# The index dots of the prompt in the second projection job, and all selection rounds before the attention stage

## The chip, the cores and the metric

The kernel runs on one core of a Trainium2 chip. Its engines work at the same time and wait for each other by semaphores: TensorE (PE in the profile; PEld is its weight load), VectorE (DVE), ScalarE (ACT), GpSimd (POOL) and SyncE (SP), which here only starts DMAs. The metric is the time of one execution on the device in microseconds (us), as a median of several runs.

## The reference

One decoding step of one layer with two attention mixers (NSA and DSA), for a prompt of 512 tokens and for 8 sequences of 4 new tokens each ("the samples", 256 cached tokens in two pages of 128 behind each). Only the DSA mixer's choice of keys is touched by the change. The prompt's part of it:

```
dots  = einsum('bthd,bsd->bths', idx_q, idx_k) * IDX_DIM ** -0.5        # 4 heads of 64
score = einsum('bths,bth->bts', relu(dots), idx_w) * IDX_HEADS ** -0.5
score = where(causal, score, NEG)
_, sel = top_k(score, 128)                                             # per token
# softmax attention over the selected keys only
```

The first block of 128 tokens has no more than 128 keys, so nothing is chosen there; the blocks t = 1, 2 and 3 choose 128 keys of 256, 384 and 512.

## The kernel before, in words

**Stages.** A first stretch makes the modulation and the normalised input. Then come six projection jobs (`T_JOBS`), each a matrix product of all tokens with some 256 to 512 columns of the input weights: the index job, key/values of NSA, queries of NSA, queries of DSA, window keys, keys of DSA. After them 51 attention units (`UNITS`), then gates, up projections and the output.

**A projection job.** Its weights come in two DMAs, and are used in four pieces. Each piece is split into a high half (ScalarE, L1552) and a low half (GpSimd L845 in these jobs), and every product is made of three matmuls (L935 to L937). Four tiles of 128 tokens are accumulated in PSUM banks 0 to 3, the samples' tile in bank 4 (L1069). When the job ends, ScalarE and VectorE read the tiles; VectorE multiplies by the rotary tables (L1939 to L1941), GpSimd adds the two products (L871). A tile of the next job waits until VectorE has read the tile in its bank. ScalarE splits the next job's first piece ahead of its reads of the tiles.

**Helper operations.** `_plan_aux` (L77) lists small pieces of work, `AUX`, each with a job from 1 to 5, a kind, a number and the engine that reads its result ("a" ScalarE, "v" VectorE). TensorE does those of a job after the first of its four pieces, in the order of the list, in PSUM banks 5 to 7 in turn; a bank must have been read before it is written again three entries later. The kinds that matter here: `qi`, `ki`, `si` transpose the index queries and keys out of the first job's tiles; `ikT` (0 to 3) transposes the samples' cached index keys; `dots` (t, h) is one head's product for block t (TensorE L1231, ScalarE's Relu into one of two buffers L1650, VectorE's weighted sum into `score` L1958); `sdots` and `ssum` are the same for the samples; `q`, `qs`, `k`, `kn` transpose queries and keys; `raw`, `hid`, `ck`, `cvp`, `cvs` belong to the compressed keys and values.

**SyncE's queue.** All weights are started by SyncE in the order of `LOADS`, each after the one before in its slot has been used. Cached pages are copied in between: sixteen page copies for the index keys, and sixteen each for the two halves of the compressed branch. All three go into the same tile `cached`, so the second set waits until the index keys have been transposed out of it, counted by the position of the last such entry in `AUX`:

```
sp.wait_ge(aux_done, AUX_AT[("ikT", 3) if step == 1 else ("raw", (0, 3))] + 1)     # L724
```

The second set stands directly ahead of the first weights of the fourth job (`CACHED_BEFORE`, entry ("w", 3, 0)); the page number of each copy is loaded into a register first (L715), and a wait of the queue ahead of a copy stands at that line in the trace.

**Selection.** One round takes the eight largest of a row with a maximum instruction and replaces them by a marker (L2003, L2004); sixteen rounds take 128. A mask at the end turns what is left into NEG and the marker into zero (L2013). `rounds(t, n)` does n rounds for block t. Before, block 1 is done in the third job, block 2 in the fourth and fifth, block 3 in the fifth and sixth, and its last four rounds and all three masks are single VectorE operations between the attention units (`SELECT_AT`, `select_step`, L2027 and L2029). The units that need the scores are the DSA units at the end of the attention stage, from the 35th on.

Of the kernel before, what the change touches and what calls it, by code (L numbers as in the profile page):

```python
# [13 lines left out]
P = 128  # L14
D = 1024
KT = D // P
SEQ = 512
# [29 lines left out]
TAKEN = -3e38  # L47
# [29 lines left out]
def _plan_aux():  # L77
    aux = []

    def add(at, kind, n, e):  # L80
        aux.append((at, kind, n, e))

    def queries(at, which, pairs):
        for j in pairs:
            add(at, "q", (which, j), "av"[j % 2])

    for kind, n, e in (("mod", (4, 0), "a"), ("qi", 0, "a"), ("modT", (4, 0), "v"), ("qi", 1, "v"), ("ki", 0, "a"),
                       ("si", 0, "v")):
        add(1, kind, n, e)
    for kind, n, e in (("cmpT", 0, "v"), ("cmpT", 1, "a"), ("k", SLC, "a"), ("kn", SLC, "v"), ("ikT", 0, "a"),  # L90
                       ("ikT", 1, "v"), ("ikT", 2, "a"), ("ikT", 3, "v")):
        add(2, kind, n, e)
    for t in (1, 2, 3):
        for h in range(4):
            add(2, "dots", (t, h), "a")
            if (t, h) == (1, 1):
                add(2, "sdots", 0, "a")
    add(2, "ssum", 0, "v")
    queries(3, PLAIN, range(4))
    add(3, "qs", PLAIN, "v")  # L100
    queries(3, ROT, range(2))
    for n in range(4):
        add(3, "raw", (0, n), "av"[n % 2])
    queries(3, ROT, range(2, 4))
    for kind, n, e in (("qs", ROT, "v"), ("hid", 0, "a"), ("mod", (4, 1), "a"), ("ck", 0, "v"), ("modT", (4, 1), "v")):
        add(3, kind, n, e)
    queries(4, DSAQ, range(2))
    for n in range(4):
        add(4, "raw", (1, n), "av"[n % 2])
    queries(4, DSAQ, range(2, 4))  # L110
    for kind, n, e in (("qs", DSAQ, "v"), ("hid", 1, "a"), ("mod", (5, 0), "a"), ("cvp", 0, "v"), ("cvs", 0, "a"),
                       ("cvs", 1, "v"), ("modT", (5, 0), "v")):
        add(4, kind, n, e)
    for kind, n, e in (("mod", (5, 1), "a"), ("selx", 0, "a"), ("selx", 1, "a"), ("modT", (5, 1), "v"),
                       ("grow", 0, "v"), ("grow", 1, "v"), ("k", WIN, "a"), ("kn", WIN, "v")):
        add(5, kind, n, e)
    return aux
# [225 lines left out]
def build(nc, a, o):  # L343
    ctx = ExitStack()
    with ctx:
# [31 lines left out]
        top8 = sb("top8", [P, 8])  # L377
# [1420 lines left out]
        def _(dve):  # L1798
# [3 lines left out]
            def tell(s):  # L1802
                told[id(s)] = told.get(id(s), 0) + 1
                latest[:] = [s, told[id(s)]]
                return s, 1
# [137 lines left out]
            def aux(slot):  # L1943
                for i, (at, kind, n, e) in enumerate(AUX):
# [34 lines left out]
                    if kind == "ck":  # L1979
                        rounds(2, 8)  # L1980
                    elif kind == "cvp":
                        rounds(2, 4)
                        rounds(3, 4)
                    dve.wait_ge(aux_done, i + 1)
                    if kind == "ssum":
                        tt(scoreS[:, :], src[0:NS, 0:NKS], tb("midx", NS), ALU.add).then_inc(*tell(aux_dve))
# [19 lines left out]
            def rounds(t, count):  # L2006
                for _ in range(count):
                    take_top(score[:, t - 1, 0:P * (t + 1)], P)

            def mask_rest(row):  # L2010

                own()
                return ts(row, row, 0.99 * TAKEN, NEG, ALU.is_gt, ALU.mult)  # L2013

            SELECT_AT = tuple(range(7, 29, 2))

            def select_step(n):

                own()
                row = score[:, 2, 0:SEQ]
                if n >= 8:
                    t = n - 7
                    mask_rest(score[:, t - 1, 0:P * (t + 1)]).then_inc(*tell(dve_step))
                elif n % 2 == 0:
                    dve.max(top8[:, :], row).then_inc(*tell(dve_step))  # L2027
                else:
                    dve.match_replace(out=row, in_to_replace=top8[:, :], in_values=row, imm_value=TAKEN)\  # L2029
                        .then_inc(*tell(dve_step))  # L2030

            def select_samples():
                dve.wait_ge(aux_dve, sum(x[3] == "v" for x in AUX[:AUX_AT[("ssum", 0)] + 1]))
# [8 lines left out]

            for job in range(G0):
                aux(job)
                if job == 2:
                    rounds(1, 16)
                elif job == 3:
                    select_samples()
                    rounds(2, 4)
                elif job > 3:  # L2050
                    rounds(3, 4)
                read_tiles(job)
            dve.wait_ge(t_act, act_tiles(J_WIN, 3))

# [110 lines left out]

            for i in range(len(UNITS) + LAG + 4):
                if i in SELECT_AT:
                    select_step(SELECT_AT.index(i))
                if i < len(UNITS):
                    mask_max(i)  # L2170
                if 0 <= i - LAG < len(UNITS):
                    copy_turned(i - LAG)
                if 0 <= i - 1 < len(UNITS):
                    gate_over_sum(i - 1)
                for w, u in LAST_OF.items():
                    if u == i - LAG - 4 and w in SAMPLE_OWNERS:
                        copy_samples(w)
                for w, u in LAST_OF.items():
                    if u == i - LAG - 2:
                        copy_out(w)  # L2180
# [109 lines left out]
```

## Time and profile before

| what | value |
|---|---|
| median of 3 runs | 618.58 us (617.23 to 623.91) |
| profiled execution | 616.9 us, span 615.1 us |
| TensorE busy | 585.8 us, 95% of the span |
| VectorE busy | 337.8 us, 55% |
| ScalarE busy | 247.6 us, 40% |
| GpSimd busy | 151.4 us, 25% |
| mean granted TensorE clock | 0.993 |

The span runs from the first to the last instruction; the time around it is the 1.8 us between the two numbers. An engine is idle while it waits; the trace names in brackets how long it was idle before an instruction and which engine's instruction, or which DMA, ended that. The granted clock of TensorE is a share of 2.4 GHz.

### The profile page before, as it was taken

The numbers are of one execution on the slowest core, as the hardware profiler recorded it, in microseconds if no ns is written. First come the engines' busy times: TensorE is split into PE (matmuls) and PEld (weight loads), VectorE is DVE, ScalarE is ACT, GpSimd is POOL, SyncE is SP. The second block draws the span as 40 slices with busy tenths as digits, with TensorE's granted clock in tenths as the row PEclk, the third lists the DMA queues.
The fourth block names the chain that finished last, engine by engine and source line by source line (L and its number), as shares of the span: only waits on it lengthen the run. The fifth ranks groups of instructions, "written<-read, shape, count | busy, mean of one in ns | idle before, by whom it ended". The sixth has DMA issues, their size and how long they took to land.

```text
span 615.1 us, 12161 instructions
## 1 busy us (share of the span) xinstructions
PE 585.8 (95%) x4630; PEld 481.0 (78%) x4630; DVE 337.8 (55%) x847; ACT 247.6 (40%) x549; POOL 151.4 (25%) x196
## 2 busy tenths in 40 slices
PE   4999999998999999989999999999999999999995
PEld 1487776765776887766766769999999999998784
DVE  0454025968978556878766654442322633227873
ACT  6232245143131345656567545343222232223443
POOL 1226350360350445643644430000000000000130
PEclk9899999999899999999999999999999999999999
DMA  9991731421452264001301207229332242434003
GB/s 305 385 343 26 289 128 39 143 67 52 131 156 73 71 174 139 2 1 44 95 3 52 87 4 189 84 69 267 119 69 76 87 113 69 100 108 137 1 30 117
DMA packets 52426, 68.37 MB, mean 111 GB/s; under 512 B 5089, under 2 KB 34969, under 8 KB 52208
## 3 DMA queue, kind: packets, MB, share of 16 engines
q1 hardware_dynamic: 49744, 56.85, 30.4%
q10 hardware_dynamic: 1808, 6.31, 3.0%
q0 software_dynamic: 816, 4.43, 1.8%
q8 instruction: 37, 0.61, 0.4%
q14 instruction: 21, 0.17, 0.1%
HBM read 62.99 MB, written 6.66 MB: 113 GB/s over the span
## 4 chain that ended last, share of the span: by engine, by line
PE 85%; DVE 9%; issue 3%; ACT 2%; DMA 1%; POOL 0%; SPq 0%; DVEq 0%; ACTq 0%
PE psum L1162 29%; PE psum L935 8%; PE psum L937 7%; PE psum L936 7%; PE psum L1424 5%; PE psum L1392 4%; PE psum L1347 4%; PE psum L1262 3%; PE psum L1069 2%; PE psum L961 2%; DVE psum L2080 2%; PE psum L950 1%; DVE score L2004 1%; DVE top L2003 1%; DVE rT L1999 1%
## 5 line engine op out<-in xcount | busy, mean ns | idle before, releaser
L1552 ACT ACTIVATE w_hi<-stage 128x1024 fp32r<-128x1024 f32 (+2 forms) x56 | 56.1, 1002 | 159.8 <-PE psum L1162 94.0
L1894 DVE TENSOR_TENSOR w_lo<-stage,w_hi 128x1024 fp32r<-128x1024 f32 x34 | 41.7, 1225 | 111.2 <-ACT w_hi L1552 108.0
L1162 PE MATMUL psum<-hT_hi,w_hi 128*128 128x272 f32 x368 | 76.4, 289 | 0.6 <-DVE w_lo L1894 0.6
L1162 PE MATMUL psum<-hT_lo,w_hi 128*128 128x272 f32 x368 | 76.2, 288 | 0.0
L1162 PE MATMUL psum<-hT_hi,w_lo 128*128 128x272 f32 x368 | 75.9, 288 | 0.0
L845 POOL TENSOR_TENSOR w_lo<-stage,w_hi 128x1024 fp32r<-128x1024 f32 (+2 forms) x22 | 44.2, 2008 | 107.9 <-ACT w_hi L1552 107.9
L935 PE MATMUL psum<-w_hi,hT_hi 128*128 128x512 f32 (+3 forms) x192 | 69.4, 361 | 0.7 <-issue 0.5
L936 PE MATMUL psum<-w_hi,hT_lo 128*128 128x512 f32 (+3 forms) x192 | 66.8, 348 | 0.0
L937 PE MATMUL psum<-w_lo,hT_hi 128*128 128x512 f32 (+3 forms) x192 | 66.7, 347 | 0.0
L926 POOL TENSOR_TENSOR y<-y,final_g 128x512 f32<-128x512 f32 (+1 forms) x5 | 7.8, 1588 | 217.2 <-ACT merged L1782 217.2
L1162 PEld LDWEIGHTS psum<-hT_hi,w_hi 128*128 128x128 f32 x368 | 57.8, 188 | 1.1 <-DVE w_lo L1894 1.1
L1162 PEld LDWEIGHTS psum<-hT_hi,w_lo 128*128 128x128 f32 x368 | 57.8, 189 | 0.0
L1162 PEld LDWEIGHTS psum<-hT_lo,w_hi 128*128 128x128 f32 x368 | 57.5, 189 | 0.0
L1725 ACT ACTIVATE prob<-psum,softmax_stats 128x384 f32<-128x384 f32 (+2 forms) x96 | 49.3, 526 | 10.9 <-DVE softmax_stats L2080 10.6
L935 PEld LDWEIGHTS psum<-w_hi,hT_hi 128*128 128x128 f32 x192 | 36.4, 190 | 11.2 <-issue 3.1
L906 POOL TENSOR_SCALAR prob<-prob,softmax_stats,gates 128x384 f32<-128x384 f32 (+2 forms) x64 | 38.5, 615 | 17.4 <-DVE softmax_stats L2127 17.4
L2080 DVE CUSTOM_DVE_ANT_0 psum<-psum,tab 128x128 f32<-128x128 f32 (+5 forms) x78 | 34.3, 486 | 11.0 <-PE psum L1347 6.7
L937 PEld LDWEIGHTS psum<-w_lo,hT_hi 128*128 128x128 f32 x192 | 36.6, 190 | 4.5
L936 PEld LDWEIGHTS psum<-w_hi,hT_lo 128*128 128x128 f32 x192 | 36.6, 190 | 3.8
L1392 PE MATMUL psum<-tab,prob 128*128 128x128 f32 x240 | 32.9, 278 | 3.4 <-DVE probT L2137 3.2
L1392 PEld LDWEIGHTS psum<-tab,prob 128*128 128x128 f32 x240 | 26.4, 142 | 11.3 <-DVE probT L2137 4.2
L1424 PE MATMUL psum<-probT,v_slc_win_dsa 128*64 128x128 f32 x480 | 33.3, 279 | 0.0
(346 smaller groups left out, 1122.0 us busy)
## 6 DMA issues: line engine op xcount, KB each, us to landing
stage<-in_w_in SPq DMA_DIRECT2D x14, 1024.0 KB, 5.3
stage<-in_w_ada SPq DMA_DIRECT2D x8, 1024.0 KB, 10.2
stage<-in_w_in SPq DMA_DIRECT2D x10, 512.0 KB, 5.3
staging<-in_x_prompt ACTq DMA_DIRECT2D x4, 512.0 KB, 5.7
cached<-in_cache_nsa_kv SPq DMA_DIRECT2D x32, 64.0 KB, 2.3
stage<-in_cache_nsa_kv SPq DMA_DIRECT2D x16, 128.0 KB, 2.1
stage<-in_state_nsa_win_kv SPq DMA_DIRECT2D x2, 1024.0 KB, 7.2
stage<-in_cache_dsa_kv SPq DMA_DIRECT2D x16, 128.0 KB, 2.1
```

Of the source, the lines that this page charges most:

```text
L845: last = pool.tensor_tensor(dst, src, hi.bitcast(F32), ALU.subtract)
L906: last = pool.tensor_scalar(x, x, s[:, 8 + m * g + k:9 + m * g + k], 1.0 if br == DSA else gates[:, t, at:at + 1], ALU.mult, ALU.mult)
L935: mm(out, left[0], right[0], start=first, stop=False, skip_group_check=True)
L936: mm(out, left[1], right[0], start=False, stop=False, skip_group_check=True)
L937: return mm(out, left[0], right[1], start=False, stop=last, skip_group_check=True)
L1162: last = mm(out[:, h, :], left[w][:, k, P * x:P * x + P], halves(mov[m])[:, h, :], start=(k == 0 and w + m == 0), stop=(k == tiles - 1 and ...
L1392: last = pe.transpose(bank[4 + g][:, P * n:P * n + P], src[:, g, P * n:P * n + P], ident)
L1424: last = mm(out[64 * g:64 * g + 64, P * t:P * t + P], V[br][:, n, HD * g:HD * g + HD], pt[:, g, c0 + P * n:c0 + P * n + P], start=(first a ...
L1552: last = A(dst, src, ACT.Copy)
L1725: x = A(prob[:, i % 4, g, c0:c0 + n], src[g][:, c0:c0 + n], ACT.Exp, bias=s[:, at:at + 1], scale=-1.0, accum_out=s[:, 4 + at:5 + at])
L1894: last = tt(dst, src, hi.bitcast(F32), ALU.subtract)
L2080: return dve.tensor_tensor_reduce(out=x, in0=x, in1=mask, scale=-SCALE, scalar=-TAKEN, op0=ALU.add, op1=ALU.min, accum_out=s[:, at:at + 1])
```

## The change

All twelve `dots` of the prompt move from the third job's helper operations to the end of the second job's, ahead of the transposes of the cached index keys. The samples' dots (`sdots`) stay in the third job, now behind `ikT`; their sum (`ssum`) goes into the fourth, behind the four plain queries. The selection rounds are dealt out anew: block 1 has 6 rounds in the second and 10 in the third job; block 2 has 4 in the third, 8 with `ck` and 4 in the fourth; block 3 has 6 with `cvp`, 5 in the fifth and 5 in the sixth job. Between the attention units only the three masks are left, at the units 7, 12 and 17.

```
@@ _plan_aux
                        ("si", 0, "v")):
         add(1, kind, n, e)
+    for t in (1, 2, 3):
+        for h in range(4):
+            add(1, "dots", (t, h), "a")
     for kind, n, e in (("cmpT", 0, "v"), ("cmpT", 1, "a"), ("k", SLC, "a"), ("kn", SLC, "v"), ("ikT", 0, "a"),
                        ("ikT", 1, "v"), ("ikT", 2, "a"), ("ikT", 3, "v")):
         add(2, kind, n, e)
-    for t in (1, 2, 3):
-        for h in range(4):
-            add(2, "dots", (t, h), "a")
-            if (t, h) == (1, 1):
-                add(2, "sdots", 0, "a")
-    add(2, "ssum", 0, "v")
+    add(2, "sdots", 0, "a")
     queries(3, PLAIN, range(4))
+    add(3, "ssum", 0, "v")
@@ aux, on VectorE
                     if kind == "ck":
                         rounds(2, 8)
                     elif kind == "cvp":
-                        rounds(2, 4)
-                        rounds(3, 4)
+                        rounds(3, 6)
@@ the steps between the attention units
-            SELECT_AT = tuple(range(7, 29, 2))
+            SELECT_AT = (7, 12, 17)
-            def select_step(n):
+            def select_step(t):
                 own()
-                row = score[:, 2, 0:SEQ]
-                if n >= 8:
-                    t = n - 7
-                    mask_rest(score[:, t - 1, 0:P * (t + 1)]).then_inc(*tell(dve_step))
-                elif n % 2 == 0:
-                    dve.max(top8[:, :], row).then_inc(*tell(dve_step))
-                else:
-                    dve.match_replace(out=row, in_to_replace=top8[:, :], in_values=row, imm_value=TAKEN)\
-                        .then_inc(*tell(dve_step))
+                mask_rest(score[:, t - 1, 0:P * (t + 1)]).then_inc(*tell(dve_step))
@@ the projection jobs, on VectorE
                 aux(job)
-                if job == 2:
-                    rounds(1, 16)
+                if job == 1:
+                    rounds(1, 6)
+                elif job == 2:
+                    rounds(1, 10)
+                    rounds(2, 4)
                 elif job == 3:
                     select_samples()
                     rounds(2, 4)
                 elif job > 3:
-                    rounds(3, 4)
+                    rounds(3, 5)
                 read_tiles(job)
```

In the code the jobs are counted from 0: `add(1, ...)` and `job == 1` are the second job.

## Rows read from the trace of the kernel before

**Rows 1.** First part of the page: busy us, share of the span, instructions.
```profile
PE 585.8 (95%) x4630; PEld 481.0 (78%) x4630; DVE 337.8 (55%) x847; ACT 247.6 (40%) x549; POOL 151.4 (25%) x196
```

**Rows 2.** Timeline of TensorE, third job's helpers to the fourth's: start, length, instruction, [idle].
```profile
94.41 1.13 PE L1231 MATMUL psum<-kz_idx,qT_idx 128*128 128x256 f32 x4
95.47 3.72 PE L1221 MATMUL psum<-rT,qT_dsa 64*128 64x256 f32 x16
...
99.25 7.14 PE L1231 MATMUL psum<-kz_idx,qT_idx 128*128 128x256 f32 x20
106.33 0.67 PE L1226 MATMUL psum<-relu_dots_sample,tab 128*32 128x288 f32 x2
...
125.51 1.08 PE L1069 MATMUL psum<-stage,h_samples 128*32 128x128 f32 x32 [0.40 <-POOL w_lo L845]
...
132.86 2.00 PE L1175 MATMUL psum<-tab,staging 128*128 128x128 f32 x16
```

**Rows 3.** Waits of SyncE's queue: line, released by, us in total, times, longest.
```profile
SPq L715 <- PE psum L1215: 19.8, 1, 19.8
```

**Rows 4.** Timeline of SyncE's DMA issues.
```profile
95.16 21.05 SPq L733 DMA_DIRECT2D cached<-in_cache_nsa_kv  x16
116.30 0.53 SPq L790 DMA_DIRECT2D stage<-in_w_in  x1
...
225.12 8.17 SPq L809 DMA_DIRECT2D stage<-in_cache_nsa_kv  x8
```

**Rows 5.** Timelines of ScalarE, GpSimd and VectorE at the third job's end.
```profile
121.92 1.06 ACT L1552 ACTIVATE w_hi<-stage 128x1024 fp32r<-128x1024 f32 x1 [7.97 <-DMA stage<-in_w_in]
...
123.06 2.40 POOL L845 TENSOR_TENSOR w_lo<-stage,w_hi 128x1024 fp32r<-128x1024 f32 x1 [6.64 <-ACT w_hi L1552]
...
124.52 0.29 DVE L1939 TENSOR_TENSOR staging<-psum,tab 128x128 f32<-128x128 f32 x1 [0.23 <-DVE score L2004]
```

**Rows 6.** Timelines of TensorE, ScalarE and VectorE in the second job.
```profile
64.60 0.21 PE L1200 MATMUL psum<-tab,staging 32*64 32x32 f32 x1
...
64.66 1.19 ACT L1662 ACTIVATE kz_idx<-psum 64x512 f32<-64x512 f32 x2 [1.51 <-PE psum L1175]
...
79.92 0.28 DVE L1939 TENSOR_TENSOR staging<-psum,tab 32x128 f32<-32x128 f32 x1 [14.32 <-ACT v_slc_win_dsa L1585]
```

**Rows 7.** Timeline of VectorE: sums of the dots in the third job.
```profile
100.54 1.10 DVE L1958 SCALAR_TENSOR_TENSOR score<-relu_dots,idx_w,score 128x256 f32<-128x256 f32 x2 [0.25 <-ACT relu_dots L1650]
...
105.67 2.52 DVE L1958 SCALAR_TENSOR_TENSOR score<-relu_dots,idx_w,score 128x512 f32<-128x512 f32 x3
```

**Rows 8.** Timeline of VectorE: its first tile of the fifth and sixth job.
```profile
209.81 0.28 DVE L1939 TENSOR_TENSOR staging<-psum,tab 32x128 f32<-32x128 f32 x1 [4.31 <-ACT gates L1592]
...
228.32 0.28 DVE L1939 TENSOR_TENSOR staging<-psum,tab 32x128 f32<-32x128 f32 x1 [2.83 <-ACT v_slc_win_dsa L1590]
```

**Rows 9.** Stretches: length, busy us of PE, PEld, DVE, ACT, POOL; granted clock; DMA.
```profile
152.00:153.00 1.00, 0.01 (x2) 0.00 (x0) 0.73 (x3) 0.99 (x2) 0.00 (x0) 1.00 0.72 115
...
155.60:159.00 3.40, 3.40 (x10) 2.66 (x9) 3.17 (x11) 1.06 (x1) 1.64 (x1) 0.50 0.75 232
...
267.50:269.40 1.90, 0.01 (x1) 0.00 (x0) 1.90 (x11) 1.79 (x10) 1.57 (x4) 1.00 0.00 0
608.40:612.90 4.50, 0.00 (x0) 0.00 (x0) 2.22 (x4) 1.74 (x4) 0.00 (x0) 1.00 0.08 29
613.00:615.00 2.00, 0.00 (x0) 0.00 (x0) 0.00 (x0) 0.00 (x0) 0.00 (x0) 0.50 0.55 206
```

**Rows 10.** Timelines of VectorE and GpSimd: a replacement, two masks, a split beside one.
```profile
266.92 0.68 DVE L2029 MATCH_REPLACE8 score<-top,score 128x512 f32<-128x512 f32 x1
...
297.74 0.41 DVE L2013 TENSOR_SCALAR score<-score 128x384 f32<-128x384 f32 x1
...
164.56 1.45 DVE L2013 TENSOR_SCALAR score_sample<-score_sample 32x288 f32<-32x288 f32 x1
...
163.44 2.41 POOL L845 TENSOR_TENSOR w_lo<-stage,w_hi 128x1024 fp32r<-128x1024 f32 x1 [3.70 <-ACT w_hi L1552]
```

More of the change, by code:

```diff
@@ L2167, in _ @@
                 if i in SELECT_AT:
-                    select_step(SELECT_AT.index(i))
+                    select_step(SELECT_AT.index(i) + 1)
                 if i < len(UNITS):
```

## The prediction, made before the result was known

> **What bounds the kernel now.** I read the page's first part, then the waits, then the timeline of each engine around the moved work. The first part shows TensorE busy in 585.8 of 615.1 us [rows 1]: time can only be won or lost where TensorE stands still, or where the change gives it more to do. So the question for every moved piece is not how long it takes, but what TensorE finds ready afterwards.
>
> The tightest such place in the first six jobs is the seam between the third and the fourth job. TensorE starts the fourth job at 125.51 after only 0.40 us of idle time, released by the low half of that job's first weights on GpSimd [rows 2]. Followed back: GpSimd made it from 123.06 to 125.46, ScalarE its high half from 121.92 to 122.98, and ScalarE had waited 7.97 us for the weights' DMA [rows 5]. That DMA is issued at 116.30 by SyncE, straight behind sixteen page copies that take 95.16 to 116.21, 1.32 us each [rows 4]. And SyncE had stood 19.8 us at L715, the first page's register load, released by TensorE's L1215 [rows 3]: that is the wait of L724 for the last transpose of the cached index keys (ikT 3). TensorE turns from these transposes to the dots at 94.41 [rows 2]. So a chain of 31.1 us runs from ikT 3 (94.4) to the fourth job's first matmul (125.5), nearly all of it SyncE, DMA, ScalarE and GpSimd, and it ends 0.4 us after TensorE runs out of work. The reader is to see that anything put on TensorE ahead of ikT 3 delays the fourth job one for one; the same work behind ikT 3, where it is now, is covered by the chain.
>
> **The change part by part.** *The twelve dots.* Before, they follow ikT 3: 95.47 - 94.41 = 1.06 us, then, behind the samples' dots, 106.33 - 99.25 = 7.08 us [rows 2], 8.1 in all. After, the same 8.1 stand in the second job, ahead of ikT 3. There they also bring a wait: the first dot needs the index keys' copies on ScalarE, which run from 64.66 to 65.85, while TensorE's last matmul of that group ends at 64.81 [rows 6]: 1.04 us, which before was covered by the job's next quarter. VectorE's sums of the dots set nearly the same pace (1.10 us for two of 256 columns, 2.52 for three of 512 [rows 7], about 8.9 for twelve), and the last sums lie behind the last dot. ikT 3 therefore comes 8.1 + 1.04, say 9.2 us later; bounds 7.7 (no wait, a little less stall than before) and 10.0 (the pace of the sums in full).
>
> *SyncE's queue.* Nothing else in it changes. Behind that wait stand the sixteen copies, the fourth job's first weights and its compression weights; the latter are needed only behind the fourth job's first helpers (132.86 [rows 2]). I keep 1.32 us a page, as in the one stretch of the same copies into the same tile, so the first weights land 9.2 us later. Behind ScalarE's wait for them stand its reads of the third job's tiles, behind these VectorE's rotary products, and behind GpSimd's low half its rotary sums; all start 9.2 us later too. TensorE would begin the fourth job at 125.5 + 9.2 = 134.7. **+9.2.**
>
> *What TensorE saves in the third job* does not shorten this. It loses the 8.1 us of dots and the 0.6 of the samples' sum (106.33 [rows 2]), and the samples' dots no longer have two dots in front of them while the last ikT copy is made (+0.9 at most). TensorE runs out at 125.1 + 9.2 - 7.8 = 126.5 and idles some 8.2 us instead of 0.4. This idle time is inside the 9.2, not on top.
>
> *Selection rounds.* In the second job six rounds follow the sums, in VectorE's idle stretch of 14.32 us before 79.92 [rows 6]. A round is a maximum and a replacement; of 512 columns the latter takes 0.68 [rows 10], a round about 1.5, one of 256 columns less. Sums of 8.9 and six rounds of at most 9 are 18 us, in a stretch that is now 14.3 + 9.2 = 23.5 long: covered. If not, the second job's rotary products would be late, and the third job's first tiles with them. In the third job ten rounds and four take the place of sixteen; VectorE came from them only at 124.52, 1.5 us after ScalarE had done with the weights [rows 5]; now they end inside TensorE's idle time. So the fourth job's first four tiles are no longer paced by VectorE: they took (132.86 - 126.59) / 4 = 1.57 us each, the third job's last twelve (125.11 - 107.00 - 1.0 for the samples between) / 12 = 1.42 [rows 2]. That is **-0.6**; bounds 0 and -0.7. The extra round in the fifth and the sixth job, 1.5 us each, goes into idle stretches of 4.31 and 2.83 us [rows 8]: nothing; without that cover up to 1.5 each.
>
> *The samples' sum in the fourth job.* 0.6 us on TensorE and one addition on VectorE (0.4 by the mask of 384 columns [rows 10]), in a group where both wait for each other's copies. **+0.6**, bounds 0 and 1.0.
>
> *The clock.* Idle time of 8 us has another price. The gap before 269.4 (1.9 us, TensorE busy 0.01) left the granted clock at 1.00; after the last matmul it stood at 1.00 for 4.5 us more and was then at 0.50, the 1.2 GHz level; and behind idle time at 152 it was 0.50 from 155.6 to 159.0, with the engine busy throughout: half of 3.4 us, 1.7, were lost there [rows 9]. A gap of 8.2 is longer than the 4.5, so I expect the fourth job to begin at the low level and to lose as much: **+1.7**. Bounds 0 and 3.4.
> The Trainium skill, "TensorE: Matmul & The Clock Gate", section "HAM oscillation — how this bites in real kernels", says that a wait for a DMA between two groups of matmuls lets the clock fall, so that the second group starts cold. The row of the end agrees with that; by the row of the short gap alone the sum would be 1.7 lower.
>
> *The attention units.* Four maxima and four replacements, each of about 0.68, leave VectorE; the three masks come earlier. TensorE feels it only where VectorE ends its idle time: from 267.5 to 269.4, with VectorE busy throughout [rows 9]. There a replacement goes (266.92 to 267.60 [rows 10]) and the mask of 384 columns comes in (0.41): **-0.3**, bounds 0 and -0.8. The first mask takes the place of a maximum, and is no longer by that row. A mask is not always short: one of 32x288 took 1.45 and ended at 166.01, 0.16 after a GpSimd operation that had begun before it; one of 128x384 took 0.41 [rows 10].
> The Trainium skill, "SBUF — State Buffer", section "Who interferes with whom", makes GpSimd and such a VectorE operation hold a shared port in turn. With the long price for the mask in the critical place the term would be +0.7 instead of -0.3.
>
> **The sum:** 9.2 - 0.6 + 0.6 + 1.7 - 0.3 = +10.6 on the profiled execution's 616.9 us (span 615.1): 627.5. The median of the three runs, 618.58, is 1.7 above the profiled one, their lowest 617.23 is 0.3 above; I go by the profiled one, since the runs' own scatter is upward.
>
> **The rivals.**
> 1. *The page copies go faster when they start later.* Eight page copies of the later attention stage took 8.17 us, 1.02 each [rows 4]. At that price sixteen save 4.8: 622.7. For it: nothing else loads then. Against it: these copies have another shape, and the sixteen were issued at an even pace.
> 2. *Not slower: the weights still come in time.* The place is the wait of L724 and the queue behind it. If the chain from ikT 3 to the weights had 8 us of slack, TensorE would carry only its two new waits (1.0 and 0.9) less the idle 0.4, the 0.6 of the tiles and the 0.3 in the attention: +0.6, 617.5; with the stretch at 0.50 from 155.6 gone too, 615.8. The point from which it decides: a page copy must cost no more than 1.32 - 8/16 = 0.82 us. No stretch shows that; the waits put 0.40 us of slack on the wrong side already.
> 3. *Slower still.* The sums pace the dots in full (+0.8), the clock loses two stretches (+1.7), and the masks meet GpSimd (+1.0): up to 631.0.
> That the dots are not really moved ahead of ikT can't be: the list of the helper operations is taken in order by every engine, and SyncE counts the same list.
>
> **How the numbers follow.** The forecast (625 to 629.5, by the bounds of its small terms) has 0.70, rival 1 0.09, rival 2 0.07, rival 3 beyond the forecast 0.14. The time is the likeliest, 627.5. The range runs from 621.5 (takes in rival 1) to 631; outside lie rival 2 and the tail of rival 3, together below 0.2. About 1% is what a measurement of this kernel can tell from no change, so slower means above 624.8: 0.70 and 0.14 less 0.06 for the low end of the forecast, 0.78. Within 1%: rival 1, most of rival 2 and those 0.06, 0.18. Faster: 0.04.
>
> **What would show it.** Right: SyncE's sixteen copies begin near 104 instead of 95; ScalarE's high half of the fourth job's first weights is released by a DMA near 131; TensorE idle about 8 us before it, released by GpSimd's low half; a stretch at 0.50 right after. Wrong: copies at about 0.8 us each, or TensorE idle below 2 us at that seam, or dots in the second job that take over 11 us with their wait. In the attention stage the gap near 268 (shifted) should shrink by a few tenths only. The prediction fails if the fourth job's first weights wait for something other than the page copies.

## The result and the profile after

| | before | changed |
|---|---|---|
| median of 6 runs each, same chip | 619.22 us (617.23 to 623.91) | 627.81 us (626.39 to 629.45) |
| profiled execution | 616.9 us, span 615.1 | 629.06 us, span 627.3 |
| mean granted TensorE clock | 0.993 | 0.977 |

The ratio is 1.0128, with a 95% interval of 1.009 to 1.0167: slower by 1.3%. Ratios, here and below, are estimated from the single runs, leave out those that lie over 1.5% above the fastest of their kernel (three of run 7's twelve, one of run 11's), and so are not the quotients of the medians shown. The forecast was 627.5.

The line numbers of the changed kernel are mostly one lower than before. First part of its page (compare [rows 1]):

```profile
PE 589.4 (94%) x4630; PEld 485.7 (77%) x4630; DVE 336.6 (54%) x847; ACT 247.6 (39%) x549; POOL 151.5 (24%) x196
```

TensorE has the same 4630 matmuls, which take 3.6 us more, and its span is 12.2 us longer. The 3.6 us go with the lower clock shown below; the other 8.6 us are waiting. Timeline of TensorE (start, length, instruction, idle time before it and what ended it); it answers to [rows 2, 6]:

```profile
65.43 0.21 PE L1199 MATMUL psum<-tab,staging 32*64 32x32 f32 x1
66.83 9.49 PE L1230 MATMUL psum<-kz_idx,qT_idx 128*128 128x256 f32 x24 [1.18 <-ACT kz_idx L1661]
...
103.59 2.13 PE L1214 MATMUL psum<-tab,cached 128*64 128x128 f32 x16
...
106.69 3.69 PE L1220 MATMUL psum<-rT,qT_dsa 64*128 64x256 f32 x16 [0.96 <-DVE rT L1997]
...
136.03 1.94 PE L1068 MATMUL psum<-stage,h_samples 128*32 128x128 f32 x32 [7.39 <-POOL w_lo L844]
...
145.23 2.00 PE L1174 MATMUL psum<-tab,staging 128*128 128x128 f32 x16
147.16 0.67 PE L1225 MATMUL psum<-relu_dots_sample,tab 128*32 128x288 f32 x2
```

Read it against the kernel before, line by line. The second job's helpers end 0.83 us later (65.43 against 64.60), ahead of the change; in the fourteen profiled executions of this document that row starts between 64.23 and 66.86, so this is scatter of the start-up. The dots then come 1.18 us after the transposes and take 9.49 us. The first tile of the fourth job stands 10.52 us later (136.03 against 125.51), with 7.39 us of idle time instead of 0.40, ended by the same instruction as before, GpSimd's low half. The samples' dots wait 0.96 us for the last ikT copy (106.69), as the prediction had it (0.9 at most); TensorE runs out of work later by that, and the idle time at the seam is shorter. SyncE's wait for ikT 3, its longest at L714, and its DMA issues, which answer to [rows 3, 4]:

```profile
SPq L714 <- PE psum L1214: 19.8, 1, 19.8
```

```profile
106.47 20.51 SPq L732 DMA_DIRECT2D cached<-in_cache_nsa_kv  x16
127.09 0.54 SPq L789 DMA_DIRECT2D stage<-in_w_in  x1
127.84 0.81 SPq L797 DMA_DIRECT2D stage<-in_cmp_w  x1
```

The copies begin 11.31 us later and keep their pace (20.51 / 16 = 1.28 us a page, 1.32 before), and the weights are issued straight behind them. ScalarE, GpSimd and VectorE at the seam, which answer to [rows 5]:

```profile
132.50 1.06 ACT L1551 ACTIVATE w_hi<-stage 128x1024 fp32r<-128x1024 f32 x1 [15.03 <-DMA stage<-in_w_in]
...
133.63 2.35 POOL L844 TENSOR_TENSOR w_lo<-stage,w_hi 128x1024 fp32r<-128x1024 f32 x1 [13.69 <-ACT w_hi L1551]
...
134.27 0.29 DVE L1938 TENSOR_TENSOR staging<-psum,tab 128x128 f32<-128x128 f32 x1 [8.05 <-ACT staging L1586]
```

Here the reader sees that VectorE had been idle for 8.05 us as well: its rounds were over, so nothing but the weights' DMA holds the seam. The granted clock around it, and at three other places (columns as in [rows 9]):

```profile
66.80:70.00 3.20, 3.17 (x8) 2.60 (x9) 0.97 (x2) 0.92 (x3) 0.00 (x0) 0.52 0.60 248
128.70:131.00 2.30, 0.00 (x0) 0.00 (x0) 0.00 (x0) 0.00 (x0) 0.00 (x0) 1.00 0.94 324
131.00:136.00 5.00, 0.00 (x0) 0.00 (x0) 1.53 (x6) 3.12 (x5) 2.37 (x2) 0.53 0.85 261
136.03:141.20 5.17, 5.17 (x40) 4.02 (x41) 4.41 (x11) 1.66 (x2) 4.28 (x5) 0.50 0.01 3
167.00:171.00 4.00, 4.00 (x22) 3.36 (x22) 3.36 (x12) 1.06 (x1) 0.74 (x1) 1.00 0.93 316
230.00:234.00 4.00, 4.00 (x21) 3.61 (x21) 3.41 (x11) 1.23 (x2) 1.28 (x1) 0.57 1.08 354
```

The clock falls to the 1.2 GHz level inside the wait and stays there for 5.17 us of the fourth job. Behind the start-up two more stretches are low: the beginning of the dots (66.8 to 70), and 230 to 234. The work that ran low at 155.6 before stands at 167 to 171 here, at a clock of 1.00; in the sum of what the clock costs, 230 to 234 takes its place.

VectorE in the second, fifth and sixth job (sums, rounds and the first tile; compare [rows 7, 8]), and in a second fence the one gap of the attention stage that the prediction named ([rows 9, 10]):

```profile
68.60 0.48 DVE L1957 SCALAR_TENSOR_TENSOR score<-relu_dots,idx_w,tab 128x256 f32<-128x256 f32 x1 [2.17 <-issue]
...
77.98 0.43 DVE L2001 MAX8 top<-score 128x8 f32<-128x256 f32 x1
...
91.14 0.28 DVE L1938 TENSOR_TENSOR staging<-psum,tab 32x128 f32<-32x128 f32 x1 [7.29 <-ACT v_slc_win_dsa L1584]
...
221.53 0.28 DVE L1938 TENSOR_TENSOR staging<-psum,tab 32x128 f32<-32x128 f32 x1 [2.80 <-ACT gates L1591]
...
241.35 0.28 DVE L1938 TENSOR_TENSOR staging<-psum,tab 32x128 f32<-32x128 f32 x1 [2.55 <-ACT v_slc_win_dsa L1589]
```

```profile
278.10 0.36 DVE L2011 TENSOR_SCALAR score<-score 128x384 f32<-128x384 f32 x1
...
281.89 1.14 PE L1391 MATMUL psum<-tab,prob 128*128 128x128 f32 x8 [1.23 <-DVE probT L2129]
```

The moved rounds are covered at these three tiles: VectorE still waits 7.29, 2.80 and 2.55 us after them. In the attention stage the gap shrinks to 1.23 us.

### The profile page after: what moved, and what is told of

Same layout as the page of the kernel before. It is cut to its first block, busy times and chain, and to the rows that moved or that the text cites. A ratio compares the mean times of both kernels' runs of the same rounds, so it can differ in the third digit from the quotient of the medians.

```text
span 627.3 us, 12161 instructions
## 1 busy us (share of the span) xinstructions
PE 589.4 (94%) x4630; PEld 485.7 (77%) x4630; DVE 336.6 (54%) x847; ACT 247.6 (39%) x549; POOL 151.5 (24%) x196
## 4 chain that ended last, share of the span: by engine, by line
PE 63%; DVE 4%; issue 2%; ACT 1%; POOL 1%; DVEq 0%; ACTq 0%; POOLq 0%
PE psum L1161 29%; PE psum L1423 4%; PE psum L1346 4%; PE psum L1391 4%; PE psum L934 4%; PE psum L936 3%; PE psum L935 3%; PE psum L1261 1%; DVE psum L2072 1%; PE psum L1068 1%; PE psum L1468 1%; ACT prob L1724 1%; PE psum L1360 1%; PE psum L1351 1%; PE psum L1372 1%
## 5 line engine op out<-in xcount | busy, mean ns | idle before, releaser
L934 PE MATMUL psum<-w_hi,hT_hi 128*128 128x512 f32 (+3 forms) x192 | 70.7, 368 | 0.3 <-issue 0.3
L934 PEld LDWEIGHTS psum<-w_hi,hT_hi 128*128 128x128 f32 x192 | 37.7, 196 | 9.6 <-issue 3.2
```

The costliest lines, as they stand in the source:

```text
L934: mm(out, left[0], right[0], start=first, stop=False, skip_group_check=True)
```

## The experiments

The theory: everything that TensorE does ahead of ikT 3 delays the fourth job's first weights one for one, since sixteen page copies stand between; the wait that follows also costs clock. The rivals: the dots in the second job, or the new places of the rounds, cost by themselves. All ratios are to the kernel before in runs on the same chip. Positions in a trace contain each trace's own start-up (64.23 to 66.86).

| | kernel | copies begin | idle at the seam | median us | ratio (95%) |
|---|---|---|---|---|---|
| 5 | 4 dots moved, old rounds | 99.51 | 1.59 | 622.48 | 1.0033 (1.0002 to 1.0064) |
| 4 | 8 dots moved, old rounds | 101.70 | 3.98 | 625.43 | 1.0103 (1.0046 to 1.0159) |
| 3 | 12 dots moved, old rounds | 105.46 | 4.04 | 628.92 | 1.0136 (1.0083 to 1.019) |
| | the change | 106.47 | 7.39 | 627.81 | 1.0128 (1.009 to 1.0167) |
| 1 | the change, weights ahead of the copies | 106.90 | none | 618.66 | 0.9979 (0.9956 to 1.0002) |
| 2 | before, weights ahead of the copies | 96.73 | 0.43, for VectorE | 619.56 | 0.9988 (0.995 to 1.0026) |
| 7 | the change, ikT ahead of the dots | 88.07 | none | 619.2 | 0.9949 (0.9915 to 0.9983) |

**1 and 2. SyncE's order.** One entry decides what the second set of copies stands ahead of; the fourth job's compression weights (`cmpw`) come right behind its first weights.

```
-CACHED_BEFORE = [("w", 1, 1), ("w", 3, 0), ("cmpw", 1, 0)]
+CACHED_BEFORE = [("w", 1, 1), ("cmpw", 0, 0), ("cmpw", 1, 0)]
```

In the changed kernel:

> The changed kernel, with one thing exchanged in SyncE's queue: the fourth job's first weights are started ahead of the sixteen page copies, not behind them. TensorE, ScalarE, VectorE and GpSimd have the same instructions in the same order. Theory (the page copies behind ikT 3 hold those weights): the weights are there before the third job ends, the 7.4 us of idle time ahead of the fourth job go, and with them the 5 us at the 1.2 GHz level behind it (2.6 us lost): 627.8 - 10.0, some 617 to 619. Rival 1 (the dots cost as much by themselves where they now stand, in TensorE's time of the second job): the gap is only moved on, and the time stays at 625 or above. Rival 2 (the selection rounds' new places hold VectorE up): no change, 627 to 628.

In the kernel before:

> The kernel before with the same exchange in SyncE's queue. Theory: there the weights were late by 0.4 us only, and VectorE's rounds end at the same place, so at most 0.5 us go: 618 to 619, no difference that can be measured. If the order of SyncE's queue had a price or a gain of its own, apart from the dots, it would show here: then the time moves by more than 2 us.

SyncE and TensorE in the first of them (four weight DMAs now run on into 99, ahead of the copies):

```profile
60.91 38.48 SPq L789 DMA_DIRECT2D stage<-in_w_in  x4
106.90 20.57 SPq L732 DMA_DIRECT2D cached<-in_cache_nsa_kv  x16
```

```profile
128.99 1.08 PE L1068 MATMUL psum<-stage,h_samples 128*32 128x128 f32 x32
```

The dots, the rounds, the copies and their time are those of the changed kernel; only the weights no longer stand behind the copies. The idle time is gone, and all of the loss with it. Both rivals fall as the cause of the loss: taken together, the dots in the second job and the rounds' new places cost nothing here that can be told from the kernel before. (Single parts may still have a price that others pay back: the wait ahead of the dots is the subject of runs 8 and 10.) In the kernel before the same exchange gains nothing, since 0.40 us was all that the queue cost there.

**3, 4 and 5. The dose.** From the kernel before, with its old rounds and masks, 12, 8 and 4 dots are moved; the rest stay behind ikT 3. The edit for 4:

```
                        ("si", 0, "v")):
         add(1, kind, n, e)
+    for t in (1,):
+        for h in range(4):
+            add(1, "dots", (t, h), "a")
...
-    for t in (1, 2, 3):
+    for t in (2, 3):
         for h in range(4):
             add(2, "dots", (t, h), "a")
-            if (t, h) == (1, 1):
+            if (t, h) == (2, 1):
                 add(2, "sdots", 0, "a")
```

> The kernel before with the twelve dots alone moved into the second job; the samples' sum and all selection rounds and masks stay where they were before. Theory (the dots ahead of ikT 3 are the whole loss): as slow as the changed kernel or a little slower, 626 to 629, with TensorE idle for 7 to 8 us ahead of the fourth job. Rival (a good part of the loss comes from the new places of the rounds or of the samples' sum): 622 or less.

> As the run with the dots alone, but only the eight of the blocks 1 and 2 move; the four of block 3 stay behind ikT. Theory: ikT 3 is later by the new wait of 1.2 us and some 5 us of dots; TensorE is idle 4 to 5 us ahead of the fourth job, about as long as the granted clock stood after the last matmul before it fell (4.5 us). So +6 us without a fall of the clock, up to +8 with one: 624.5 to 627, between the kernel before and the changed one, and the first page copy begins 6 us later than before. Rival (something that comes all at once, such as the clock or the second job's order, makes the loss): the time of the run with all twelve.

> The kernel before, with only the four dots of block 1 (256 columns) moved into the second job; the other eight stay behind ikT 3. Theory (everything put ahead of ikT 3 delays the fourth job's weights one for one): four dots of 256 columns are 2.1 us at the pace of the kernel before, and the wait for the index keys' copies is 1.2, so the page copies begin near 98.5 instead of 95.2, TensorE waits 2 to 3 us for GpSimd's low half at the seam, and the time is 2.5 to 4 us above the kernel before. With eight dots moved the copies began 6.5 later and the time was some 6 longer, with twelve 10.3 later and 9 longer: this is the small end of that line. Rival (the delay only hurts once the wait is long enough for the granted clock to fall): no stretch at 0.50 behind the seam and less than 1.5 us above the kernel before.

SyncE's copies and TensorE with 12, 8 and 4 dots moved, one fence each; for 8 and 4 the clock of a stretch just behind the seam:

```profile
105.46 20.51 SPq L732 DMA_DIRECT2D cached<-in_cache_nsa_kv  x16
...
110.62 1.14 PE L1225 MATMUL psum<-relu_dots_sample,tab 128*32 128x288 f32 x2 [1.12 <-DVE relu_dots_sample L1963]
...
134.94 1.94 PE L1068 MATMUL psum<-stage,h_samples 128*32 128x128 f32 x32 [4.04 <-POOL w_lo L844]
```

```profile
101.70 20.53 SPq L735 DMA_DIRECT2D cached<-in_cache_nsa_kv  x16
...
131.34 1.94 PE L1071 MATMUL psum<-stage,h_samples 128*32 128x128 f32 x32 [3.98 <-POOL w_lo L847]
```

```profile
132.00:134.00 2.00, 2.00 (x26) 1.48 (x19) 1.80 (x4) 1.06 (x1) 1.73 (x2) 0.50 0.03 8
```

```profile
99.51 20.83 SPq L736 DMA_DIRECT2D cached<-in_cache_nsa_kv  x16
...
129.33 1.08 PE L1072 MATMUL psum<-stage,h_samples 128*32 128x128 f32 x32 [1.59 <-POOL w_lo L848]
```

```profile
130.00:132.00 2.00, 2.00 (x23) 1.55 (x16) 1.80 (x4) 1.06 (x1) 1.73 (x2) 1.00 0.03 8
```

The delay follows the dose, as the theory says: counted from the last helper of the second job's first group (64.55, 64.23 and 65.92, before 64.60), the copies begin 4.4, 6.9 and 9.0 us later than before, and 10.5 later in the change. The times come in the same order, 0.3%, 1.0% and 1.4% longer, though the intervals of 8 and 12 dots overlap. With 4 dots the wait is 1.59 us, where 2 to 3 had been expected, and the clock behind it stays at 1.00. At that dose both marks of the rival are there: no low clock behind the seam, and a median only 1.4 us above the kernel before on its chip, where the theory had 2.5 to 4. The interval of the ratio, 0.1 to 4.0 us, holds both, and in the trace the fourth job does begin 3.8 us later (129.33 against 125.51, 1.2 of it at the seam, 1.2 ahead of the dots, the rest by the clock behind that wait), and its first helper 3.15 us later (136.01 against 132.86). So the delay is shown and its price at this size is not resolved. With 8 the clock is at 0.50 behind the wait and that price comes on top. In the run with 12 the expected time came out, the expected idle time (7 to 8 us) did not: the samples' sum, right behind the samples' dots with no other dots between, waits 1.12 us for VectorE, and TensorE is itself later at the seam by that, by the sum itself and by a stretch at 0.51 behind it (110.62 to 114.00).

**6 and 9. Is the clock a price of the wait?** In the changed kernel, TensorE is kept busy in its wait by seven or nine matmuls whose result nobody reads (their bank was free).

```
+                if job == 3:
...
+                    for _ in range(7):
+                        mm(bank[5 + i % 3][:, 0:SEQ], qTi[:, 0, 0:P], kzi[:, 0, 0:SEQ], start=True, stop=True)
                 for n in range(FIRST[job], FIRST[job + 1]):
                     pe.wait_ge(lo_made, n + 1)
```

> The changed kernel, with seven matmuls more on TensorE (128 x 512 each, some 0.9 us, their result is read by nobody) in its wait ahead of the fourth job, so that it is busy there and not idle; nothing else is moved. Theory (the clock is a price of its own on top of the late weights): no stretch at 0.50 behind the seam, the fourth job still begins when GpSimd's low half is there, and the time is 2 to 3 us below the changed kernel, 625 to 626. Rival (the low clock at the start of the fourth job is hidden by other waits): the clock stays at 1.00 and the time is that of the changed kernel, 627 to 628. Second rival (the clock falls all the same, as TensorE's work in the third job's helpers is thin anyway): a stretch at 0.50 remains and so does the time.

> The changed kernel with nine matmuls (128 x 512, result read by nobody) in TensorE's wait ahead of the fourth job, where an earlier run had seven: seven took 6.2 us and left 2.1 us idle, at a clock of 1.00, and yet 3.4 us of the fourth job then ran at 0.50 to 0.65. Nine take 7.9 us and leave 0.3. Theory (it is the idle time that is left that the clock answers to): no stretch below 1.00 between 125 and 150, fourth job begins when GpSimd's low half is there, near 136, and the time is 2 to 3 us below the changed kernel's 627.8, that is 625 to 626. Rival (a stretch at the low level turns up some four times in every execution, wherever it finds a thin place, and is only moved): the stretch at the seam goes, another one shows elsewhere, and the time stays at 627.

With seven: 627.05 us (625.55 to 630.28), ratio 1.0117 (1.0077 to 1.0158). TensorE, and the clock behind the seam:

```profile
127.59 6.17 PE L1079 MATMUL psum<-kz_idx,qT_idx 128*128 128x512 f32 x14
135.83 1.54 PE L1068 MATMUL psum<-stage,h_samples 128*32 128x128 f32 x32 [2.08 <-POOL w_lo L844]
```

```profile
136.00:139.70 3.70, 3.70 (x38) 2.84 (x31) 3.10 (x8) 1.55 (x2) 3.10 (x4) 0.54 0.02 4
```

With nine: 631.01 us (626.35 to 634.41), ratio 1.0163 (1.0112 to 1.0213). TensorE, and the clock at the seam and at three later places:

```profile
127.50 7.88 PE L1079 MATMUL psum<-kz_idx,qT_idx 128*128 128x512 f32 x18
135.37 1.08 PE L1068 MATMUL psum<-stage,h_samples 128*32 128x128 f32 x32
```

```profile
127.00:136.00 9.00, 9.00 (x45) 4.23 (x47) 2.00 (x7) 3.70 (x6) 2.99 (x3) 1.00 0.78 240
136.00:145.00 9.00, 8.98 (x62) 6.72 (x53) 5.43 (x12) 2.28 (x4) 7.29 (x5) 1.00 0.01 3
164.00:171.50 7.50, 7.50 (x23) 6.12 (x23) 6.20 (x21) 1.06 (x1) 2.37 (x1) 0.54 0.60 191
228.00:236.00 8.00, 8.00 (x41) 7.40 (x43) 5.87 (x16) 1.41 (x3) 1.27 (x1) 0.57 0.88 264
283.00:291.00 8.00, 8.00 (x47) 6.31 (x49) 2.23 (x5) 2.84 (x11) 4.65 (x9) 0.57 0.01 2
```

A full wait keeps the clock at the seam at 1.00, as the theory expects, and the fourth job begins no later. But the time does not fall. With seven it cannot be told from the change, and the second rival's outcome came: a stretch at 0.54 remains. With nine the median is 3.2 us longer, though the interval of its ratio overlaps the change's; low stretches elsewhere in this execution lose (1 - 0.54) x 7.5 + (1 - 0.57) x 16 = 10.3 us. By time the rival (the low stretches are moved, not removed) is the nearer one. That the added matmuls moved them is not shown: kernels without these matmuls have low stretches at the same work. So neither run bought back the 1.7 us of the forecast, and what decides where the stretches fall stays open.

**7. The cached keys ahead of the dots.** The other way to undo the order: SyncE's queue as in the change, ikT 0 to 3 moved into the second job.

```
+    for n in range(4):
+        add(1, "ikT", n, "av"[n % 2])
     for t in (1, 2, 3):
         for h in range(4):
             add(1, "dots", (t, h), "a")
```

> The changed kernel, with the four transposes of the cached index keys (ikT) taken out of the third job and put into the second, between the transposes of the prompt's index keys and the dots; SyncE's order is left as it is. Theory (it is the place of the dots ahead of ikT 3 that costs, not the dots in the second job): the page copies begin before 90 instead of at 106, TensorE finds the fourth job's weights ready, no idle time of over 0.5 us and no stretch at 0.50 at that seam, and the time is 616 to 619. The wait of 1.2 us ahead of the dots should go as well, since the transposes stand in it. Rival (the selection rounds' new places or the dots in the second job cost by themselves): 621 or more.

```profile
88.07 21.52 SPq L733 DMA_DIRECT2D cached<-in_cache_nsa_kv  x16
```

```profile
69.66 8.02 PE L1231 MATMUL psum<-kz_idx,qT_idx 128*128 128x256 f32 x24
```

The copies begin before 90, the seam has no wait, and the ratio, of nine runs, is 0.9949 (by the medians of all runs, 0.9969). The median is 0.2 us above the bound that was set; its runs go from 615.01 us at a granted clock of 0.988 to 626.59 at 0.976. Its profiled execution is the longest of the twelve, at a lower clock, so I read positions from it and no prices. The dots also lose their wait, since the transposes stand in it.

**8 and 10. The wait ahead of the dots.** The transposes of the prompt's index keys come two entries earlier, in 8 together with the weights ahead of the copies, in 10 alone.

```
-    for kind, n, e in (("mod", (4, 0), "a"), ("qi", 0, "a"), ("modT", (4, 0), "v"), ("qi", 1, "v"), ("ki", 0, "a"),
+    for kind, n, e in (("mod", (4, 0), "a"), ("qi", 0, "a"), ("ki", 0, "a"), ("modT", (4, 0), "v"), ("qi", 1, "v"),
                        ("si", 0, "v")):
```

> The changed kernel with the fourth job's first weights ahead of the page copies in SyncE's queue (618.7 in an earlier run), and the transposes of the prompt's index keys (ki) put two entries earlier, so that the dots find them copied. Theory (the 1.2 us wait ahead of the dots costs itself and a stretch at 0.50 to 0.6 behind it): no wait ahead of the dots, they take some 8 us instead of 9.6 with the clock at 1.00, and the time is 1.5 to 2.5 us below the version without the move, 616 to 617. Rival (the low clock there comes from the thin work of the second job's helpers as a whole): the wait goes, the clock still falls, and the time is at most 1.2 us lower, 617.5 to 618.5.

> The changed kernel with nothing but the transposes of the prompt's index keys (ki) put two entries earlier in the second job; SyncE's queue is as in the changed kernel. Theory (what stands ahead of ikT 3 delays the fourth job one for one): no wait ahead of the dots, which take 8.0 us; the page copies begin 1.2 us earlier against the second job's start (2.2 where the dots had run at the low clock), TensorE's wait at the seam shrinks little (to 6 to 7.4 us, since the third job's helpers come earlier by as much), and the time is 1 to 2.5 us below the changed kernel, 625.3 to 626.8. Rival (the wait of 1.2 us was covered by the page copies): the time stays at 627.5 or more.

With both: 616.93 us (615.85 to 618.43), ratio 0.9946 (0.9922 to 0.9969). TensorE, and the stretch of the dots:

```profile
64.88 8.01 PE L1230 MATMUL psum<-kz_idx,qT_idx 128*128 128x256 f32 x24
...
125.16 1.08 PE L1068 MATMUL psum<-stage,h_samples 128*32 128x128 f32 x32
```

```profile
64.88:72.90 8.02, 8.02 (x26) 4.61 (x26) 6.29 (x14) 5.11 (x11) 0.00 (x0) 1.00 0.63 262
```

As expected, the wait goes and the dots take 8.01 us at a clock of 1.00. This version has the lowest median of all, 0.5% below the kernel before by the ratio; by ratios it is not told apart from run 7. The whole interval lies below 1, though the gain is less than the 1% that the prediction took as its bound. Much of it may be the clock's: the profiled spans are only 1.1 us apart (614.0 against 615.1, at 0.991 and 0.993), while the twelve runs here lie at 0.986 to 0.991 and the 29 of the kernel before at 0.980 to 0.993.

With the keys earlier alone: 627.24 us (624.84 to 627.69), ratio 1.0112 (1.007 to 1.0154). The fourth job begins 2.8 us earlier than in the change, counted from the samples' first row of the second job, and still waits:

```profile
132.94 1.94 PE L1068 MATMUL psum<-stage,h_samples 128*32 128x128 f32 x32 [7.28 <-POOL w_lo L844]
```

So TensorE's work ahead of ikT 3 counts one for one in this direction too. The profiled executions differ by 3.4 us (625.70 and 629.06), but the median missed the expected 625.3 to 626.8 by 0.4 and is not told apart from the change: as a time this is unresolved.

**11 and 12. Do the rounds' places matter?** The version of 8 with rounds and masks as in the kernel before; in 11 the samples' sum stays in the third job, in 12 it is in the fourth.

```
-    add(2, "ssum", 0, "v")
     queries(3, PLAIN, range(4))
+    add(3, "ssum", 0, "v")
```

> The fastest version so far (dots in the second job with the index keys' transposes earlier, weights ahead of the page copies: 616.9), but with the selection rounds and masks dealt as in the kernel before, and the samples' sum in the third job. Theory (the new places of the rounds are worth under 1 us: 0.6 at the first tiles of the fourth job, 0.3 in the attention stage, less 0.6 for the samples' sum): 617 to 618, not told apart from it. Rival (the rounds' new places are what is gained): 619 or more, with VectorE's rounds ahead of the fourth job's first tiles or the gap in the attention stage longer by over 1 us.

> As the run with the old places of the rounds (622.5), but with the samples' sum in the fourth job, as in the fastest version (616.9): what now differs from that version is where the rounds and masks stand, and nothing else. The run before it had a wait of 1.1 us ahead of the samples' sum in the third job (TensorE waits for VectorE, with no dots left between the samples' dots and their sum), the granted clock at 0.50 behind it, and 0.6 us of the sum itself ahead of the fourth job; and a wait of 2.0 us in the attention stage, where the fastest version has 1.2, with the clock at 0.50 behind it. Theory (the wait for the samples' sum and the clock behind it made most of the 5.6 us): 617 to 620, no idle time and no low clock near 110. Rival (the places of the rounds and masks themselves cost it, by the longer wait in the attention stage and the clock behind it): 621 or more, with a stretch at 0.50 near 270 and none near 110.

11 took 622.53 us (617.94 to 627.77), ratio 1.0036 (1.0002 to 1.0069): the theory's 617 to 618 was wrong, and what the rival named (the rounds' places) is not the main cause either, as run 12 shows below. The clock at two places of it:

```profile
109.70:113.20 3.50, 3.50 (x8) 2.12 (x9) 2.18 (x7) 0.44 (x1) 2.37 (x1) 0.52 0.23 61
273.70:280.80 7.10, 7.10 (x30) 5.76 (x30) 2.29 (x6) 2.07 (x8) 4.31 (x8) 0.53 0.01 2
```

The first is behind the samples' sum, which waits 1.12 us for VectorE as in run 3. With 0.67 us for the sum itself and 1.7 for the clock that comes to 3.5, about the 3.3 us by which the way from the samples' first row of the third job to their second is longer than in 8 (25.37 against 22.05). 12 took 619.17 us (616.95 to 625.03), ratio 0.999 (0.9958 to 1.0022), with no wait and a clock of 1.00 from 105 to 115, as its theory said. Against 8 its trace shows 7.11 us instead of 6.69 from the fourth job's start to its first helper, and 1.97 instead of 1.22 us for the gap in the attention stage: 1.2 us for the rounds' places. That the other 1.5 us between the two ratios are the clock's is not shown, but its execution has a low stretch that 8 has not. TensorE ahead of it, and the clock:

```profile
153.83 0.32 PE L1267 MATMUL psum<-cmp_act,cmp_w 128*64 128x31 f32 x4 [1.23 <-issue]
```

```profile
155.00:161.00 6.00, 6.00 (x17) 4.93 (x18) 4.80 (x17) 1.06 (x1) 2.38 (x1) 0.50 0.66 221
```

## Why the prediction was right

**The chain.** Every step of it is in the trace: copies at 106.5 (forecast: near 104), ScalarE released by the DMA at 132.5 (near 131), TensorE idle 7.4 us (about 8), released by GpSimd's low half. Runs 1 and 7, which break the chain at two different links, take the loss away; 3 to 5 scale it.

**The +9.2** for the delay of the fourth job was 9.7: 10.52 less the 0.83 of the start-up. Wait and dots were 1.18 + 9.49 = 10.67 instead of 1.04 + 8.1. The extra 1.5 are the stretch at 0.52 from 66.8, which no term had; at 1.00 the dots take 8.0 (run 8). Faster copies gave 0.5 back; 0.3 less between the weights' issue and the first matmul and 0.2 less between the dots and ikT 3 make the rest. The sums did not pace the dots: that end of the bounds was not needed.

**The -0.6 and the clock's +1.7.** From the fourth job's start to its first helper it is 9.20 us, against 7.35 before and 6.69 in run 8, with the new rounds and a clock of 1.00. So the tiles gained 0.66, as forecast, and the clock lost 2.5 there instead of 1.7: it was low for 5.17 us of work, not for 3.4. That was the largest error of a term, within its bounds. Its argument was weaker than its size. The term took the stretch at 155.6 as the model of a loss behind idle time; the same wait ahead of it is in all fourteen profiled executions, and the clock fell behind it in nine. In runs 6 and 9 filling the idle time saved nothing.
The Trainium skill, "TensorE: Matmul & The Clock Gate", section "HAM oscillation — how this bites in real kernels", lets the work behind a wait for a DMA start cold. The waits of 4 and 7.4 us agree; run 12 shows a clock of 0.50 from 155 to 161, with TensorE busy in 6.00 of 6.00 us, behind a wait of 1.23 us for which its trace names no DMA, and that section's case does not cover this.

**The +0.6** of the samples' sum is its row of 0.67. Run 11 adds what the forecast did not see: behind the samples' dots in the third job the sum would have met a wait of 1.12 us, so the move to the fourth job is worth more than it costs.

**The -0.3** in the attention stage was -0.7 (a gap of 1.9 before [rows 9], 1.23 after). The mask of 384 columns runs from 278.10 to 278.46, 2.2 us ahead of the gap, so it does not stand in the critical place, and the replacement's 0.68 counts in full. The price of 1.45 that a mask might have had did not occur: the three took 0.31 to 0.42. The mask that it was read from, of 32x288, took 1.13 to 1.45 us in seven of the fourteen profiled executions and 0.30 in the other seven, the change among them.

**Sum of the traces:** 0.8 (start-up) + 9.7 + (9.20 - 7.35) + 0.6 - 0.7 = 12.2, the difference of the two spans; the low stretch at 155.6 before and the one at 230 after, 1.7 us each, cancel. The forecast's 10.6 is less by the start-up, the low clock in the dots and behind the seam, and larger by what the copies and the attention stage gave. The medians are 8.6 apart, for a reason that the forecast touched only in part: the profiled execution before is below all six runs of this comparison, the one after is the second longest of its six. That the forecast lies 0.3 us from the measured median is therefore partly luck: its 10.6 was 2.0 too much for the medians, and it was added to an execution 2.3 below the median before.

**The rivals.** Faster copies (rival 1): 1.28 us instead of 1.32 when they start later, not 1.02. Weights still in time (rival 2): 7.4 us of idle time say no, and 1.28 is far from its 0.82. Slower still (rival 3): of its three parts only the second low stretch came.

## What to carry to other kernels

Before work is moved ahead of an operation, look who waits for that operation on other engines: here a DMA queue, sixteen slow copies deep, with the next stage's weights behind them. Moving the weights ahead of the copies made the same move harmless, and with the index keys transposed two entries earlier it became a gain of 0.5% by the ratio, 1.1 us by the traces. Two operations that follow each other through another engine need something between them: when the last of the dots left, the samples' sum got a wait that they had covered.

## What was not expected of the hardware

- **Low-clock stretches come and go at the same places.** The wait of 1.18 us ahead of the dots is in seven kernels here. In four profiled executions (the change, runs 1, 4 and 5) the clock was low behind it, in three (3, 6 and 9) it stayed at 1.00; in the five without the wait (7, 8, 10, 11 and 12) it never fell there. The gap of 1.97 us in the attention stage was followed by 1.00 in run 12 and by 0.53 for 7.1 us in run 11, with the same placement of rounds and masks. The wait of 1.23 us ahead of the stretch at 155.6 in the kernel before is in all fourteen; in nine the clock fell behind it, in five (the change and runs 1, 4, 8 and 11) it did not.
- **The scatter of the runs goes with the clock.** Seventeen runs of the kernel before, on the chip of runs 9 to 11, went from 616.83 us at a mean granted clock of 0.993 to 624.86 at 0.975. A difference below 1% between two profiled executions says little until their low stretches are counted.
- **Keeping TensorE busy bought nothing.** Nine added matmuls in a wait, which delayed nothing in the trace, went with 631.0 us against 627.8, at a mean clock of 0.977 to 0.989 against 0.977 to 0.985. Whether they cost time is not resolved.
